# End states of a chunked scan contracted over 128 stacked rows, with restacked inputs and 32-column products for the input powers

## The diff under test

`u` is copied by 16 transfers into `stack`, whose 128 rows hold the four steps of 32 channels. The input powers are turned by products of 32 columns (128 in all, in place of 32 transposes of 128 x 128), which put the four powers on the four groups of 32 rows of `bt`. `end_states` has 8 matmuls over 128 rows, in place of 32 over 32 rows. The turning now follows the last q block and starts when all powers are spread. The squares move to other places in SBUF, the gates too. The head sum 3 stands between blocks 16 and 17, 4 and 5 behind 17, where 3 to 5 stood together behind 17. Three of the four SiLUs of the attention gate stand ahead of the evacuations of the last two units.

```diff
@@ -480,11 +480,13 @@
                 self.normed = place("a_normed", 30, [P, 2, D])
                 self.q, self.k = place("a_q", 0, [P, 4, S]), place("a_k", 8, [P, 2, S])
                 self.v = place("a_v", 12, [P, T, 2 * AD])
-                gate_at = (18, 20, 14, 16)
+                gate_at = (14, 16, 18, 20)
                 self.ga = [place(f"a_gate{i}", kb, [P, S]) for i, kb in enumerate(gate_at)]
                 self.att_hi = place("att_hi", 0, [P, 4, S], F32R)
                 self.att_lo = [place(f"att_lo{i}", kb, [P, S], F32R) for i, kb in enumerate(gate_at)]
-                self.sq, self.inv = place("a_squares", 14, [P, 2, S]), place("a_inverse", 91.5, [P, T * 12])
+                self.stack = place("u_stack", 14, [P, 4, 4, P])
+                self.sq = [place(f"a_squares{i}", kb, [P, S]) for i, kb in enumerate((72, 86))]
+                self.inv = place("a_inverse", 91.5, [P, T * 12])
                 self.u = place("a_u", 22, [P, 4, S])
                 self.bt = place("s_bt", 30, [P, 4, 2, S])
                 self.ca = place("s_ca", 46, [P, 5, 2, S])
@@ -518,8 +520,8 @@
                     sem("a_" + n) for n in ("window_in", "h_in", "sin_asked", "sin_ready", "b_ready", "b_spread"))
                 self.c_ready, self.c_spread, self.turns_ready, self.table_ready, self.last_window_in = (
                     sem("a_" + n) for n in ("c_ready", "c_spread", "turns_ready", "table_ready", "last_window_in"))
-                self.v_made, self.v_first, self.v_free, self.X_ready, self.y_made, self.y_ready, self.gelu_done = (
-                    sem("a_" + n) for n in ("v_made", "v_first", "v_free", "X_ready", "y_made", "y_ready", "gelu_done"))
+                self.v_made, self.stacked, self.v_free, self.X_ready, self.y_made, self.y_ready, self.gelu_done = (
+                    sem("a_" + n) for n in ("v_made", "stacked", "v_free", "X_ready", "y_made", "y_ready", "gelu_done"))
                 self.split_y, self.block_done, self.evacuated, self.squared, self.sq_summed, self.root_ready = (
                     sem("a_" + n) for n in ("split_y", "block_done", "evacuated", "squared", "sq_summed", "root_ready"))
                 self.inv_ready, self.spread, self.spread_free, self.scored, self.logged, self.expd = (
@@ -536,8 +538,8 @@
                     for j in range(2):
                         b.append((w_ev_u + slot, j, 4 + 2 * slot + j))
                 ga, gb = w_ev_ga, w_ev_gb
-                b += [(w_ev_q, 0, 0), (w_ev_q, 1, 1), (w_ev_q + 1, 0, 2), ("t", 0, 0), ("t", 1, 1), (w_ev_q + 1, 1, 2)]
-                b += [("t", 2, 0), ("t", 3, 1), ("t", 4, 2), ("t", 5, 0), ("t", 6, 1), ("t", 7, 2)]
+                b += [(w_ev_q, 0, 0), (w_ev_q, 1, 1), (w_ev_q + 1, 0, 2), (w_ev_q + 1, 1, 0)]
+                b += [("t", j, (1 + j) % 3) for j in range(8)]
                 b += [(w_ev_k, 0, 0), (ga[0], 0, 1), (ga[0], 1, 0), ("own", 0, 1), (w_ev_v, 0, 0), (ga[1], 0, 1), (ga[1], 1, 0), ("v", 0, 1)]
                 b += [(gb[0], 0, 5), (gb[0], 1, 7), (gb[1], 0, 5), (gb[2], 0, 6)]
                 self.units = b
@@ -573,6 +575,11 @@
                 sp.wait_ge(self.brow_ready, 1)
                 for a in range(2):
                     sp.dma_start(bias_rows[a, :, :], self.brow[:, a, :]).then_inc(self.rows_stored, 16)
+                W.load(sp, w_ev_q - 1)
+                sp.wait_ge(self.evacuated, 4)
+                for b in range(4):
+                    for i in range(self.Q):
+                        sp.dma_start(self.stack[32 * i:32 * i + 32, :, b, :], self.u[32 * b:32 * b + 32, :, i * P:(i + 1) * P]).then_inc(self.stacked, 16)
                 W.load(sp, w_ev_q)
                 sp.wait_ge(self.rows_stored, 32)
                 W.load(sp, w_glu)
@@ -605,11 +612,14 @@
                     if before:
                         pe.wait_ge(self.evacuated, before[-1] + 1)
                     if slot == "t":
-                        power, part = divmod(j, 2)
-                        pe.wait_ge(self.b_spread, 2 * power + 2)
-                        pad = self.bb if power == 0 else self.ca[:, 5 - power, :, :]
-                        for k in range(4):
-                            mm = pe.transpose(ps[:, bank, k * P:(k + 1) * P], pad[:, part, k * P:(k + 1) * P], ident[:, :])
+                        k, part = divmod(j, 2)
+                        pe.wait_ge(self.b_spread, 8)
+                        for b in range(4):
+                            c0 = k * P + 32 * b
+                            for power in range(4):
+                                pad = self.bb if power == 0 else self.ca[:, 5 - power, :, :]
+                                r = slice(96 - 32 * power, 128 - 32 * power)
+                                mm = pe.matmul(ps[r, bank, b * P:(b + 1) * P], pad[:, part, c0:c0 + 32], ident[:, :], start=True, stop=True)
                         mm.then_inc(self.block_done, 1)
                         return
                     if slot == "own":
@@ -626,20 +636,17 @@
                     self.dense_part(pe, m, 0, KD)
 
                 def end_states(k):
-                    pe.wait_ge(self.evacuated, self.unit("t", 7) + 1)
-                    if k >= 1:
+                    pe.wait_ge(self.evacuated, self.unit("t", 2 * k + 1) + 1)
+                    if k == 0:
+                        pe.wait_ge(self.stacked, 256)
+                    else:
                         pe.wait_ge(self.v_free, k)
-                    for first in range(2):
-                        if first:
-                            pe.wait_ge(self.v_first, k + 1)
+                    for b in range(4):
                         for part in range(2):
-                            for s in range(self.Q):
-                                for b in (first, first + 2):
-                                    r = slice(32 * b, 32 * b + 32)
-                                    c0 = 256 * (b % 2) + P * part
-                                    mm = pe.matmul(ps[:, 4 + b // 2, c0:c0 + P], self.bt[r, 3 - s, part, k * P:(k + 1) * P],
-                                                   self.u[r, k, s * P:(s + 1) * P], start=s == 0, stop=s == 3)
-                        mm.then_inc(self.v_made if first else self.v_first, 1)
+                            c0 = 256 * (b % 2) + P * part
+                            mm = pe.matmul(ps[:, 4 + b // 2, c0:c0 + P], self.bt[:, k, part, b * P:(b + 1) * P], self.stack[:, k, b, :],
+                                           start=True, stop=True)
+                    mm.then_inc(self.v_made, 1)
 
                 def own_terms(bank):
                     pe.wait_ge(self.c_spread, 8)
@@ -679,13 +686,14 @@
                     if i == 0:
                         pe.wait_ge(self.evacuated, 4)
                     for tile in range(T):
-                        mm = pe.matmul(ps[:, 6, 12 * tile + 2 * i:12 * tile + 2 * i + 2], self.sq[:, i % 2, tile * P:(tile + 1) * P],
+                        mm = pe.matmul(ps[:, 6, 12 * tile + 2 * i:12 * tile + 2 * i + 2], self.sq[i % 2][:, tile * P:(tile + 1) * P],
                                        head_sum[:, 0, 20:22], start=True, stop=True)
                     mm.then_inc(self.sq_summed, 1)
 
                 def spread(i):
                     if i == 0:
                         pe.wait_ge(self.inv_ready, 1)
+                        pe.wait_ge(self.evacuated, self.unit("t", 7) + 1)
                     if i >= 2:
                         pe.wait_ge(self.spread_free, i - 1)
                     for tile in range(T):
@@ -711,9 +719,10 @@
                 sq_sum(2)
                 end_states(0)
                 dense(16)
+                sq_sum(3)
                 dense(17)
-                for i in range(3, 6):
-                    sq_sum(i)
+                sq_sum(4)
+                sq_sum(5)
                 end_states(1)
                 dense(18)
                 for i in range(6):
@@ -861,7 +870,7 @@
                     act.wait_ge(self.evacuated, self.q_unit(i) + 1)
                     if i >= 2:
                         act.wait_ge(self.sq_summed, i - 1)
-                    act.activation(self.sq[:, i % 2, :], x, ACT.Square).then_inc(self.squared, 1)
+                    act.activation(self.sq[i % 2][:, :], x, ACT.Square).then_inc(self.squared, 1)
 
                 def tables(k):
                     act.wait_ge(self.turns_ready, k + 1)
@@ -914,13 +923,11 @@
                 square(1, self.q[:, 1, :])
                 spread_b(1)
                 evacuate_q(2)
-                evacuate_t(0)
-                evacuate_t(1)
                 spread_b(2)
                 spread_b(3)
                 square(2, self.q[:, 2, :])
                 evacuate_q(3)
-                for j in range(2, 8):
+                for j in range(8):
                     evacuate_t(j)
                 square(3, self.q[:, 3, :])
                 tables(0)
@@ -949,18 +956,20 @@
                 act.wait_ge(self.X_ready, 1)
                 evacuate(20, self.vt)
```

(10 more changed lines are left out.)

## The program it belongs to

```python
def even_layer(hn, rel_bias, w_in, w_out, q_g, k_g, sinks, log_dt, a_re, a_im, b_re, b_im, ...):
    q, k, v, gate_a, u, gate_b = split_cols(hn @ w_in, EVEN_SPLITS)      # 512, 128, 128, 512, 512, 512
    q = rms_norm(q.reshape(bsz, L, A_HEADS, A_HEAD_DIM), q_g)
    k = rms_norm(k.reshape(bsz, L, A_KV_HEADS, A_HEAD_DIM), k_g)
    att = swa_sink_attention(q, k, v, sinks, rel_bias) * jax.nn.silu(gate_a)
    ssm = s5_mixer(u, log_dt, a_re, ..., d_skip, glu_w, glu_b) * jax.nn.silu(gate_b)
    return jnp.concatenate([att, ssm], axis=-1) @ w_out

def s5_mixer(u, ...):                      # 32 groups of 16 channels, 64 complex states each
    ...
    bu_re = jnp.einsum('blgh,gph->blgp', ug, bb_re)
    bu_im = jnp.einsum('blgh,gph->blgp', ug, bb_im)
    _, _, x_re, x_im = lax.associative_scan(ssm_combine, (at_re, at_im, bu_re, bu_im), axis=1)
    y = (jnp.einsum('blgp,ghp->blgh', x_re, c_re) - jnp.einsum('blgp,ghp->blgh', x_im, c_im) + d_skip * ug)
    ...
```

## Baseline

| | |
|---|---|
| time, median of 3 runs | 1814.13 us |
| time of the profiled execution | 1817.73 us |
| span of the profiled execution | 1815.9 us |
| mean granted TensorE clock | 0.994 |
| PE busy | 1768.4 us, 97% |
| VectorE, ScalarE, GpSimd busy | 939.3 (52%), 517.1 (28%), 1014.1 us (56%) |
| TensorE's share of the chain that ended last | 93% |

### Profiler output for the unedited kernel

One profiled execution on the slowest core, in us unless ns is written; L12 is line 12 of the kernel. 1 busy time (PEld: TensorE's weight loads), 2 busy tenths in 40 slices (PEclk: granted clock), 3 DMA queues, 4 the chain that ended last, 5 costly groups with the idle time before them and its releaser, 6 DMA issues.

```text
span 1815.9 us, 24424 instructions
## 1 busy us (share of the span) xinstructions
PE 1768.4 (97%) x9583; PEld 1405.5 (77%) x9588; DVE 939.3 (52%) x1896; ACT 517.1 (28%) x1151; POOL 1014.1 (56%) x1046
## 2 busy tenths in 40 slices
PE   7999999999899999999999999999999999999998
PEld 6886678676668877779888888896667888888886
DVE  5976644694543355424662166236665356415642
ACT  3614533312532344423110011033444211101111
POOL 7623366553337733345776777555333577677762
PEclk9999999999999999999999999999999999999999
DMA  5220323221223312113323332322111233333331
GB/s 176 82 77 21 114 77 99 71 81 56 73 76 105 112 51 71 47 47 98 107 87 111 93 93 88 110 70 79 62 47 47 64 99 105 102 96 93 94 102 48
DMA packets 170994, 151.16 MB, mean 83 GB/s; under 512 B 5192, under 2 KB 145992, under 8 KB 170880
## 3 DMA queue, kind: packets, MB, share of 16 engines
q1 hardware_dynamic: 169280, 148.12, 26.5%
q10 hardware_dynamic: 1600, 1.48, 0.3%
HBM read 147.45 MB, written 2.14 MB: 82 GB/s over the span
## 4 chain that ended last, share of the span: by engine, by line
PE 93%; DVE 4%; ACT 2%; issue 1%; another core or an unknown queue 0%; DMA 0%; ACTq 0%; DVEq 0%
PE ps L281 77%; PE ps L1987 3%; PE ps L2020 2%; PE ps L2005 2%; PE ps L352 1%; PE ps L640 1%; PE ps L1486 1%; PE ps L1993 1%; PE ps L1963 1%; PE ps L1464 1%; PE ps L1407 1%; PE ps L1415 1%; PE ps L665 1%; PE ps L1423 0%; PE ps L672 0%
## 5 line engine op out<-in xcount | busy, mean ns | idle before, releaser
L127 POOL TENSOR_SCALAR w_hi<-w_raw 128x512 fp32r<-128x512 f32 x520 | 314.6, 631 | 758.7 <-PE ps L281 754.1
L131 POOL TENSOR_TENSOR w_lo<-w_raw,w_hi 128x512 fp32r<-128x512 f32 x520 | 694.6, 1366 | 11.3
L281 PE MATMUL ps<-x_hi,w_hi 128*128 128x512 f32 (+1 forms) x1448 | 537.9, 371 | 0.7 <-DVE x_lo L434 0.7
L281 PE MATMUL ps<-x_hi,w_lo 128*128 128x512 f32 (+1 forms) x1448 | 527.8, 364 | 0.0
L281 PE MATMUL ps<-x_lo,w_hi 128*128 128x512 f32 (+1 forms) x1448 | 527.4, 364 | 0.0
L281 PEld LDWEIGHTS ps<-x_hi,w_hi 128*128 128x128 f32 x1448 | 274.7, 190 | 69.3 <-issue 20.0
L281 PEld LDWEIGHTS ps<-x_hi,w_lo 128*128 128x128 f32 x1448 | 274.3, 189 | 44.0
L281 PEld LDWEIGHTS ps<-x_lo,w_hi 128*128 128x128 f32 x1448 | 274.8, 190 | 40.6 <-issue 0.5
L2281 DVE SCALAR_TENSOR_TENSOR ffn_cv<-ps,col,ffn_cv 128x510 f32<-128x510 f32 (+1 forms) x176 | 131.8, 749 | 192.5 <-ACT ffn_cv L2259 187.8
L2259 ACT ACTIVATE ffn_cv<-ps,col 128x512 f32<-128x512 f32 x88 | 63.7, 776 | 500.2 <-PE ps L281 500.2
L309 DVE TENSOR_TENSOR h<-h,ps 128x512 f32<-128x512 f32 x64 | 43.9, 688 | 261.5 <-PE ps L281 261.4
(11 more groups left out here) (345 smaller groups left out, 2425.2 us busy)
## 6 DMA issues: line engine op xcount, KB each, us to landing
w_raw<-w_up SPq DMA_DIRECT2D x88, 512.0 KB, 5.0
w_raw<-w_down SPq DMA_DIRECT2D x16, 1024.0 KB, 5.0
w_raw<-od_w_in SPq DMA_DIRECT2D x12, 1024.0 KB, 5.2
w_raw<-w_in_fox SPq DMA_DIRECT2D x10, 1024.0 KB, 5.4
w_raw<-w_in_dil SPq DMA_DIRECT2D x10, 1024.0 KB, 5.0
w_raw<-w_out SPq DMA_DIRECT2D x8, 1024.0 KB, 5.1
w_raw<-ev_w_in SPq DMA_DIRECT2D x7, 1024.0 KB, 5.5
w_raw<-w_down SPq DMA_DIRECT2D x8, 768.0 KB, 4.4
```

Source lines behind the costliest of these rows:

```text
L127: ins = pool.tensor_scalar(hi[:, c:min(c + PIECE, size)], raw[:, c:min(c + PIECE, size)], 1.0, 1.0, ALU.mult, ALU.mult)
L131: ins = pool.tensor_tensor(lo[:, c:min(c + PIECE, size)], raw[:, c:min(c + PIECE, size)], hi[:, c:min(c + PIECE, size)].bitcast(F32), ALU. ...
L281: mm = pe.matmul(o, l, r, start=start and i == 0, stop=stop and i == 2)
```

## Timing with the edit

New time over old: 0.9962, so close to no change.

The changed kernel takes 1811.61 us, median of nine runs (1810.01 to 1815.10). The kernel before, run beside it, takes 1819.43 us, median of nine (1814.03 to 1820.63). The ratio is 0.9962, 95% interval 0.9949 to 0.9974: 6.9 us faster, between 4.7 and 9.3. The profiled execution took 1812.27 us, with a span of 1810.5 us and a mean granted clock of 0.995; PE is busy for 1762.2 us.

A forecast was written before the change was run, and what follows sets the result against it. TensorE's own work was taken to bound the kernel from 62 to 149 us. 10.4 (end states) - 4.0 (turning) + 2 (clock) = 8.4 us, less about one for waits and clock, gave 1806.6 us, range 1803.0 to 1810.8.

The forecast's parts named there:

- End states: The four end-state calls, on the whole array: 1.9 us a call, 7.5 us in place of 17.9, 10.4 us less.
- Turning: Turning of the powers by 128 products of 32 columns: 7.7 us in place of 3.7, 4.0 us more.
- the strongest way to a slower one: In the turning, 32-column products don't run side by side: 30 us, not 7.7; kernel about 1828 us; slower overall 0.05.
- Waits: Turning and restacking: no wait for last power, restacking early enough; about one us off for small waits and clock falls elsewhere.
- A microsecond saved reaches the end: Between 62 and 149 us TensorE never stops, so a microsecond saved there should reach the end.
- Clock: Block behind the end states: no fall at 93 to 100 us with sums parted and full array, 2 us less.

## Looking back

### Why the prediction was right in its difference and wrong in its time

The forecast was 7.5 us less, from 1814.1 to 1806.6 us, range 1803.0 to 1810.8. Measured were 6.9 us less (4.7 to 9.3), and 1811.61 us.

**The cause of the gain.** The end states contracted over 128 rows are the gain. With them alone put back to 32 rows (and the wait between their halves with them; the states are then wrong, so that this serves for the time alone), the changed kernel took 11.5 us more by the ratios (1.0025 of before, in place of 0.9962) and was slower than the one before. The trace has 4.1 us a call at full clock with 32 rows and 1.8 to 1.9 with 128. The 32-column turning takes back 3.8 us of that. At full clock, the stretch from the first head sum to the first scores fell from 85.0 to 81.3 us, and 1.45 us of the 81.3 is idle.

The granted clock falls to half at times, and span times (1 - mean clock) estimates what that costs an execution. Taken off, the mean span is 1804.4 us before (25 executions), 1800.7 changed (9) and 1808.7 with the end states put back (12). So 3.7 us (give or take 0.5) of the 6.9 are TensorE's work less the waits, and 3.1 (give or take 0.9) are falls that cost 9.3 us in place of 12.4. The 25 and the 9 were run on different occasions; the changed kernel with its head sums in the old order, run beside the 25, has 1800.0 and 9.8. The moves in SBUF and the earlier SiLUs were not put back alone; from the first scores to the end both profiles take the same without the falls (1659.2 and 1658.6 us), so they show no effect there.

**End states: right.** Forecast were 1.9 us a call, from what the transposes of 128 x 128 took for a record; measured 1.79 to 1.88. The 10.4 us of saving were 17.9 us less 7.5; the starts of the four calls give 17.7 us, of which 1.3 were the falling clock in the second, so that the work fell by 9.1 us (16.4 to 7.3). A matmul over 128 rows takes 0.224 us (1.79 us for 8), one over 32 rows 0.128 (4.10 for 32), so a quarter of the rows cost 57% of the time. If one over 32 rows alone took as long as one over 128, which no run here tests, the two row groups in turn gained 1.75 times. The Trainium skill, "TensorEngine Tiling (Array Packing)", section "Theoretical Speedup", has up to 2 times for a tiling factor of two; the trace stays below that.

**Turning: right.** Forecast were 7.7 us for 128 products of 32 columns, by the own terms' price; measured 7.4. Four column groups really run side by side: 0.058 us a product against 0.224 for a full one. That they would not, and the kernel would take 1828 us, was named as the strongest way to a slower one; it is out.

**Waits: mostly right, and one missed.** The last power lay spread 1.5 us ahead of the turning (67.35 and 68.86 us), and the last restacking transfer was issued at 57.4 us, 21 us ahead of its use. Missed were two idle pieces of TensorE in and behind the turning, 0.77 and 0.68 us, that the profile puts down to issue. In two other executions with the same turning they were 0.60 and 0, in a third 0.71 and 0.41. Their cause was not tested. The queue that loads instructions moved two transfers of 0.02 MB near them (at 71 and 76 us), and none from 70 to 79 us before the change; whether they are the cause is open.

**"A microsecond saved reaches the end": wrong in part.** Before, VectorE had stood idle for 2.79 us ahead of the first logits. TensorE got 6.7 us earlier and VectorE's chain of scans only 3.1, so 3.6 us of lead met 2.8 of slack, and the wait for the first logits rose from 0.86 to 1.75 us. A version with the turning by 32 transposes of 128 x 128 (also for the time alone, as its powers lie on other rows) saved another 5.2 us there. VectorE took 2.6 of them at once (1.44 us for the inverse norms, 1.20 for the scaling by them), and the clock more than the rest: without the falls the span was 3.8 us shorter than the changed kernel's, but the falls cost 14.8 us in place of 9.3, and the time was no better (0.9970 of before, 0.9959 to 0.9980).

**Clock: about the right size, half of the reason refuted.** The forecast took 2 us off the block behind the end states and, within the 10.4, 1.3 us off their second call, because no fall was expected at 93 to 100 us with the sums parted and the end states on the full array. Measured over all executions are 3.1 us. Parting the sums has no part in it that can be measured: in the kernel before it gave a ratio of 0.9994 (0.9980 to 1.0008) and the same fall (clock 0.72 from 90 to 102 us), and putting them together in the changed kernel gave the same time (0.9961).

That the end states over 32 rows draw the falls in their own stretch is likely and not shown. From 70 to 115 us the granted clock was 0.92, 0.92, 0.85, 1.00 and 0.81 in the five profiles with 32 rows, and 1.00, 0.96 and 1.00 in the three with 128. That costs 4.5 us on average in the first group and 0.6 in the second. Some of it is given back: from 115 to 200 us the clock is 1.00, 0.94, 0.96, 1.00 and 1.00 in the first, and 0.96, 0.98 and 0.96 in the second, 1.7 and 2.8 us on average. Over the whole kernel the number of rows doesn't settle it: the falls cost 12.4, 11.8 and 12.5 us in the three kernels with 32 rows, 9.3 and 9.8 in two with 128, and 14.8, the most of all, in the third, the one with the turning of 128 x 128. Eight profiles are few, and the same program differs by up to 8.6 us from 70 to 115 us from one execution to the next.

Without the clock, the parts are -5.2 (work), +0.6 to 1.5 (idle pieces), +0.9 (logits): 3 to 4 us, as the 3.7 above. The lowest times agree, 1814.03 and 1810.01 us. With 3.1 for the clock that makes 6.8, for the 6.9 measured. That the forecast's 7.5 is so near is luck in part: about one was taken off for all waits, and the idle pieces and the logits cost 1.5 to 2.4.

The clock fell while PE was busy in 11.93 of 12 us (90 to 102 us, before the change). The Trainium skill, "TensorE: Matmul & The Clock Gate", section "What's actually happening", sets the gate by how busy TensorE has been of late; by the busy column of the profile this trace doesn't agree. The same section has it that the gate's watch doesn't start with the kernel; two executions of one program whose falls lie apart (none from 70 to 115 us, and 0.81 there) fit that and don't show it.

**The time itself: a wrong start.** The step that put 1811.61 us outside the range is the time that the 7.5 us were taken from. 1814.13 us was the median of three runs, 1814.03, 1814.13 and 1819.52. Nine runs, these three among them, have a median of 1819.43, with three times from 1814.0 to 1814.4 and six from 1817.2 to 1820.6, and 25 on another occasion 1818.70. From 1819.43, less 7.5, the forecast would have been 1811.9. The three runs were 5.5 us apart and showed this; the range of 7.8 us was laid around a median that lies 0.1 us above the lowest of them.

### What to carry to other kernels

A contraction over 32 rows cost more than half of one over 128 here (0.128 and 0.224 us), so stacking four of them was worth transfers with 21 us to spare and a dearer turning that lays out the other operand; products of 32 columns in turn over the four column groups cost about their share of the array (0.058 us). Before forecasting from a saving on the busiest engine, look at how long the next engine stood idle at the join: VectorE's 2.79 us here was all the lead over it that TensorE could take without a longer wait. Where falls of the clock cost 9 to 15 us of a launch, compare the spans without them as well, over several executions: that showed 3.8 us of saving in a version whose time was no better. Take the base from the spread of the runs, not from a median of three, when the effect is of the same size as the spread.

### What was not expected of the hardware

The granted clock falls to half in a stretch where TensorE is busy nearly all the time (11.93 of 12 us), and for a time that differs between executions of one program: the second call of the end states over 32 rows took 5.42 and 7.64 us in two executions of the kernel before, in place of 4.17 at full clock. An edit can change what the falls cost far from where it acts: with another turning at 70 us the falls of a launch cost 14.8 us in place of 9.3, and part of them came behind 200 us. Column groups pack better than row groups did here: 3.9 times the rate for four (0.224 us against 0.058), and 1.75 times for two of rows, if one over 32 rows alone takes as long as one over 128.
